# Local attention: values as the stationary operand, two heads' probabilities moving, and the division put off to half a head pair

## The diff under test

The weighing takes the values (128 keys x 64) as the stationary operand and streams the transposed, undivided probabilities of two heads at once (256 columns), once for every two steps and not for each step; the result comes out with the head's 64 features on the partitions. ScalarE copies it straight to `mixed` in two copies of 64x128, and nothing of it is turned. For every half of a head pair (4 blocks, 8 steps) VectorE takes the 8 inverse sums, spreads each over 64 columns of a 128x512 tile, TensorE turns that tile in four transposes, and VectorE multiplies 128x512 of `mixed` by it. The sinks' exponentials are taken for four blocks and one head at a time. The probabilities have three buffers for two, and those that wait for finished results wait for the multiplied halves.

```diff
-        wstat = sb("wstat", [P, 5, 8], F32, R_AT + 19 * KB)
+        wstat = sb("wstat", [P, 5, 16], F32, R_AT + 35 * KB)
+        wprobs = sb("wprobs", [P, 3, 3 * P], F32, R_AT + 30 * KB)
+        inverses = sb("inverses", [P, HALF], F32, R_AT + 36 * KB)
+        wprobsT = sb("wprobsT", [P, 2, 2, 3 * P], F32, R_AT + 24 * KB)
...
+        def sums_at(j):
+            return AUX[:, 0, :] if j == 2 * KT - 1 else G[:, j // 2 % 2, HALF:S]
...
-                        pe.wait_ge(s["oc"], (p - 1) * NBLK)
+                        pe.wait_ge(s["os"], 4 * (p - 1))
...
                         pe.wait_ge(s["pc"], v)
                     k0, k1 = key_blocks(v)
                     for t in range(k1 - k0):
-                        tr = pe.transpose(AUX[:, 2, t * P:(t + 1) * P], probs[:, v % 2, t * P:(t + 1) * P], ident)
+                        tr = pe.transpose(AUX[:, 2, t * P:(t + 1) * P], wprobs[:, v % 3, t * P:(t + 1) * P], ident)
                     tr.then_inc(s["pt"], 1)
-                def weigh(v):
-                    p, h = v // 16, v % 2
-                    pe.wait_ge(s["pc"], v + 1)
-                    if h == 0 and v:
-                        pe.wait_ge(s["os"], v // 2)
-                    k0, k1 = key_blocks(v)
-                    for t in range(k1 - k0):
-                        mm = pe.matmul(AUX[:, 3, h * HD:(h + 1) * HD], probsT[:, v % 2, t * P:(t + 1) * P],
-                                       vals[:, k0 + t, p // 2 * HD:(p // 2 + 1) * HD], start=(t == 0), stop=(k0 + t == k1 - 1))
-                    mm.then_inc(s["pv"], 1)
-
-                def turn_result(n):
+                def weigh(n):
                     p = n // NBLK
-                    pe.wait_ge(s["os"], n + 1)
+                    pe.wait_ge(s["pc"], 2 * n + 2)
                     if n:
                         pe.wait_ge(s["oc"], n)
-                    if n % NBLK == 0:
+                    k0, k1 = key_blocks(2 * n)
+                    for t in range(k1 - k0):
+                        mm = pe.matmul(AUX[0:HD, 3, 0:2 * P], vals[:, k0 + t, p // 2 * HD:(p // 2 + 1) * HD],
+                                       wprobsT[:, n % 2, :, t * P:(t + 1) * P], start=(t == 0), stop=(k0 + t == k1 - 1))
+                    mm.then_inc(s["pv"], 1)
+                def turn_sums(j):
+                    p, c = j // 2, j % 2
+                    if j == 2 * KT - 1:
+                        pe.wait_ge(s["pr"], U - 1)
+                    elif c == 0:
                         pe.wait_ge(evac["act"], 3 + BASE["q"]["act"] + p)
-                    pe.transpose(G[:, p % 2, 512:512 + P], O_sb[:, n % 2, :], ident).then_inc(s["ot"], 1)
+                    pe.wait_ge(s["os"], 2 * j + 1)
+                    for i in range(NBLK // 2):
+                        tr = pe.transpose(sums_at(j)[:, i * P:(i + 1) * P], inverses[:, i * P:(i + 1) * P], ident)
+                    tr.then_inc(s["ot"], 1)
                 def beside(p, u):
                     for n, q in parts_at.get(16 * p + u, ()):
...
                         if u == 4:
                             psum_waits("wo_mixed0", 0, 0)
+                            pe.wait_ge(s["os"], 4 * (KT - 1))
                         job_part(u - 4, START["wo_mixed0"], 0, Hhi, Hlo, (early_lo, 0))
                 scores(0)
...
                         scores(v + 2)
                     beside(v // 16, v % 16)
                     turn(v)
-                    if v >= 3 and v % 2:
-                        turn_result((v - 3) // 2)
-                    if v:
-                        weigh(v - 1)
-                weigh(U - 1)
-                turn_result(U // 2 - 1)
+                    if v and v % 2 == 0:
+                        weigh(v // 2 - 1)
+                    if v > 8 and v % 8 == 1:
+                        turn_sums(v // 8 - 1)
+                weigh(U // 2 - 1)
+                turn_sums(2 * KT - 1)
             def project_out(l):
                 name, ready = f"wo_mixed{l}", mixed_ready(l)
-                pe.wait_ge(*((attns["am"]["oc"], 2 * MEM_HEADS * NBLK) if l else (attns["aw"]["oc"], KT * NBLK)))
-                if l == 0:
+                if l:
+                    pe.wait_ge(attns["am"]["oc"], 2 * MEM_HEADS * NBLK)
+                else:
+                    pe.wait_ge(attns["aw"]["pr"], 2 * NBLK * KT)
+                    pe.wait_ge(attns["aw"]["os"], 4 * KT - 2)
                     psum_waits(name, 1, 1)
                     for q in range(12):
...
                 queries_high(0, 0)
                 def exp(v):
-                    if v >= 2:
-                        act.wait_ge(s["pt"], v - 1)
-                    if v >= 8:
-                        act.wait_ge(s["os"], (v - 8) // 2 + 1)
                     wait_apart(act, s["mx"], v + 1)
-                    t = slice(v % 8, v % 8 + 1)
-                    negm = wstat[:, 1, t]
-                    act.activation(wstat[:, 3, t], vcol("sinks", v // 16 * 2 + v % 2), ACT.Exp, bias=negm)
-                    e = probs[:, v % 2, 0:width(v)]
-                    act.activation(e, e, ACT.Exp, bias=negm, scale=SINK_SCALE, accum_out=wstat[:, 2, t])\
+                    t, e = slice(v % 16, v % 16 + 1), wprobs[:, v % 3, 0:width(v)]
+                    act.activation(e, e, ACT.Exp, bias=wstat[:, 0, t], scale=SINK_SCALE, accum_out=wstat[:, 1, t])\
                        .then_inc(s["pr"], 1)
+                def sinks(j):
+                    act.wait_ge(s["mx"], 8 * j + 8)
+                    for h in range(2):
+                        slots = slice(j % 2 * 8 + h, j % 2 * 8 + 8, 2)
+                        sink = act.activation(wstat[:, 2, slots], wstat[:, 0, slots], ACT.Exp, bias=vcol("sinks", j // 2 * 2 + h))
+                    return sink
                 def copies(v):
+                    n, h = v // 2, v % 2
                     act.wait_ge(s["pt"], v + 1)
-                    if v >= 2:
-                        act.wait_ge(s["pv"], v - 1)
-                    act.copy(probsT[:, v % 2, 0:width(v)], AUX[:, 2, 0:width(v)]).then_inc(s["pc"], 1)
+                    if n >= 2:
+                        act.wait_ge(s["pv"], n - 1)
+                    act.copy(wprobsT[:, n % 2, h, 0:width(v)], AUX[:, 2, 0:width(v)]).then_inc(s["pc"], 1)
                 def result(n):
                     p, b = n // NBLK, n % NBLK
-                    wait_apart(act, s["ot"], n + 1)
-                    act.copy(mixed[:, p, b * P:(b + 1) * P], G[:, p % 2, 512:512 + P]).then_inc(s["oc"], 1)
+                    wait_apart(act, s["pv"], n + 1)
+                    for h in range(2):
+                        copied = act.copy(mixed[h * HD:(h + 1) * HD, p, b * P:(b + 1) * P], AUX[0:HD, 3, h * P:(h + 1) * P])
+                    copied.then_inc(s["oc"], 1)
                 exp(0)
                 for v in range(U):
                     p, u = v // 16, v % 16
                     if v + 1 < U:
+                        if v % 8 == 7:
+                            sinks(v // 8)
                         exp(v + 1)
+                    else:
+                        sinks(v // 8).then_inc(s["pr"], 1)
                     copies(v)
                     if v >= 3 and v % 2:
                         result((v - 3) // 2)
...
+                        act.wait_ge(s["os"], 4 * (EARLY + 1))
-                        act.wait_ge(s["oc"], (u // 2 + 1) * NBLK)
+                        act.wait_ge(s["os"], 4 * (u // 2 + 1))
-                    act.wait_ge(attns["aw"]["oc"], KT * NBLK)
+                    act.wait_ge(attns["aw"]["os"], 4 * KT)
...
                 heads(0, 0)
                 def peak(v):
-                    t, p, b, h = slice(v % 8, v % 8 + 1), v // 16, v % 16 // 2, v % 2
-                    mx, negm = wstat[:, 0, t], wstat[:, 1, t]
-                    if v >= 2:
-                        dve.wait_ge(s["pt"], v - 1)
+                    t, p, b, h = slice(v % 16, v % 16 + 1), v // 16, v % 16 // 2, v % 2
+                    mx, negm = wstat[:, 4, t], wstat[:, 0, t]
+                    if v >= 3:
+                        dve.wait_ge(s["pt"], v - 2)
                     wait_apart(dve, s["sc"], v + 1)
                     mask = wmask[:, P:] if b == 0 else wmask[:, 0:width(v)]
-                    chain.link(dve.tensor_tensor_reduce(probs[:, v % 2, 0:width(v)], scored(p % 2, v, width(v)), mask,
+                    chain.link(dve.tensor_tensor_reduce(wprobs[:, v % 3, 0:width(v)], scored(p % 2, v, width(v)), mask,
                                                         1.0, -3e38, ALU.add, ALU.max, mx))
                     sink = neg_sinks[:, 2 * p + h:2 * p + h + 1]
                     dve.tensor_scalar(negm, mx, -SINK_SCALE, sink, ALU.mult, ALU.min).then_inc(s["mx"], 1)
-                def scale_out(n):
-                    dve.wait_ge(s["pr"], 2 * n + 2)
-                    t = slice(2 * n % 8, 2 * n % 8 + 2)
-                    total, inv = wstat[:, 2, t], wstat[:, 4, t]
-                    chain.link(dve.tensor_tensor(total, total, wstat[:, 3, t], ALU.add))
```

(30 more changed lines are left out.)

## The program it belongs to

```python
def window_gqa(q, k, v, sinks):
    ...
    scores = jnp.einsum('bnqhgd,bnkhd->bnhgqk', qb, kb,
                        preferred_element_type=jnp.float32) * (ATTN_HEAD_DIM ** -0.5)
    ...
    scores = jnp.where(mask[None, :, None, None], scores, NEG)
    s = sinks.astype(jnp.float32).reshape(ATTN_KV_HEADS, ATTN_GROUP)[None, None, :, :, None, None]
    m = jnp.maximum(jnp.max(scores, axis=-1, keepdims=True), s)
    p = jnp.exp(scores - m)
    probs = p / (jnp.sum(p, axis=-1, keepdims=True) + jnp.exp(s - m))
    out = jnp.einsum('bnhgqk,bnkhd->bnqhgd', probs.astype(v.dtype), vb)
    return out.reshape(B, S, Q_W)
```

## Baseline

| what | value |
|---|---|
| median of three runs | 3335.5 us |
| the profiled execution, its own time | 3338.16 us |
| its span in the profile | 3336.4 us |
| TensorE busy over the span | 3263.4 us (98%) |
| VectorE, ScalarE busy over the span | 2042.4 us (61%), 1517.2 us (45%) |
| the attention's 128 steps, start to end | about 218 to 494 us |
| TensorE, VectorE, ScalarE busy in 218 to 250 us (32 us) | 27.45, 25.09, 19.99 us; granted clock 0.92 |
| the same in 284 to 317 us (33 us, 16 steps) | 32.60, 23.66, 22.32 us; granted clock 1.00 |
| the same in 416 to 460 us (44 us) | 40.71, 31.82, 29.01 us; granted clock 1.00 |
| the same in 460 to 494 us (34 us) | 32.34, 23.31, 24.70 us; granted clock 0.85 |
| sum of TensorE's busy time in 218 to 494 us (276 us) | 264.44 us |

### Profiler output for the unedited kernel

One profiled execution on the slowest core, in us unless ns is written; L12 is line 12 of the kernel. 1 busy time (PEld: TensorE's weight loads), 2 busy tenths in 40 slices (PEclk: granted clock), 3 DMA queues, 4 the chain that ended last, 5 costly groups with the idle time before them and its releaser, 6 DMA issues.

```text
span 3336.4 us, 43242 instructions
## 1 busy us (share of the span) xinstructions
PE 3263.4 (98%) x15426; PEld 2684.3 (80%) x15426; DVE 2042.4 (61%) x2598; ACT 1517.2 (45%) x2700; POOL 1519.6 (46%) x1073
## 2 busy tenths in 40 slices
PE   8999999999999999999999999999999999999999
PEld 7778888888888887778888888888788888767887
DVE  6666771854444476885285444448868668766455
ACT  6446660544444445774154444445555455433011
POOL 1121114457777740024345777774734444434340
PEclk9999999999999999999999999999999999999999
DMA  6010012334444439831242323334455555555241
GB/s 220 20 45 17 18 41 89 145 120 161 155 151 166 175 139 228 202 80 51 89 145 90 112 101 105 110 114 141 139 168 190 186 170 177 174 174 183 94 151 64
DMA packets 128574, 425.56 MB, mean 128 GB/s; under 512 B 12384, under 2 KB 16992, under 8 KB 111232
## 3 DMA queue, kind: packets, MB, share of 16 engines
q1 hardware_dynamic: 109248, 319.73, 28.3%
q0 software_dynamic: 6992, 54.53, 6.0%
q10 hardware_dynamic: 12144, 48.83, 4.0%
HBM read 382.93 MB, written 93.32 MB: 143 GB/s over the span
## 4 chain that ended last, share of the span: by engine, by line
PE 80%; DVE 8%; ACT 4%; issue 4%; POOL 2%; DMA 1%; ACTq 0%; DVEq 0%; SPq 0%; POOLq 0%
PE G L1276 21%; PE AUX L1683 13%; PE G L2016 11%; PE G L1746 11%; PE G L1770 4%; PE G L2075 3%; PE G L1515 2%; PE AUX L1577 2%; PE AUX L1796 2%; PE AUX L1908 2%; PE AUX L1644 1%; POOL slot_lo L1046 1%; PE AUX L1567 1%; PE G L1398 1%; PE AUX L1557 1%
## 5 line engine op out<-in xcount | busy, mean ns | idle before, releaser
L1201 POOL TENSOR_TENSOR cell_lo<-pair_raw,cell_hi 128x512 fp32r<-128x512 f32 x182 | 287.5, 1582 | 386.2 <-ACT cell_hi L2878 385.7
L997 POOL CAST whi<-wraw 128x1024 fp32r<-128x1024 f32 (+1 forms) x69 | 70.8, 1026 | 578.3 <-PE G L1276 236.7
L1276 PE MATMUL G<-Hhi,whi 128*128 128x512 f32 x720 | 295.1, 410 | 5.5 <-DVE Hlo L3445 2.8
L1276 PE MATMUL G<-Hhi,wlo 128*128 128x512 f32 x720 | 281.5, 391 | 0.0
L1276 PE MATMUL G<-Hlo,whi 128*128 128x512 f32 x720 | 281.3, 391 | 0.0
L1046 POOL TENSOR_TENSOR slot_lo<-raw_even,slot_hi 128x512 fp32r<-128x512 f32 x156 | 207.6, 1332 | 114.8 <-ACT slot_hi L2461 113.2
L1046 POOL TENSOR_TENSOR slot_lo<-raw_odd,slot_hi 128x512 fp32r<-128x512 f32 x156 | 204.8, 1316 | 102.7 <-ACT slot_hi L2461 102.7
L3669 DVE TENSOR_TENSOR X<-G,X 128x1024 f32<-128x1024 f32 x120 | 146.7, 1223 | 142.6 <-PE G L1746 142.6
L2016 PE MATMUL G<-Hhi,cell_hi 128*128 128x512 f32 x520 | 213.2, 410 | 13.4 <-DVE ya L4010 7.7
L2016 PE MATMUL G<-Hhi,cell_lo 128*128 128x512 f32 x520 | 203.9, 392 | 0.0
L2016 PE MATMUL G<-Hlo,cell_hi 128*128 128x512 f32 x520 | 203.9, 392 | 0.0
(11 more groups left out here) (606 smaller groups left out, 9531.0 us busy)
## 6 DMA issues: line engine op xcount, KB each, us to landing
wraw<-wjobs SPq DMA_DIRECT2D x96, 512.0 KB, 3.6
b_hi<-operand_tiles SPq DMA_DIRECT2D x60, 512.0 KB, 6.4
b_lo<-operand_tiles SPq DMA_DIRECT2D x60, 512.0 KB, 7.0
sum_blocks<-pair_blocks POOLq DMA_DIRECT2D x13, 2048.0 KB, 10.0
pair_raw<-sum_blocks SPq DMA_DIRECT2D x104, 256.0 KB, 2.6
Hhi<-operand_tiles SPq DMA_DIRECT2D x52, 512.0 KB, 6.5
Hlo<-operand_tiles SPq DMA_DIRECT2D x52, 512.0 KB, 8.0
pair_raw<-pair_blocks SPq DMA_DIRECT2D x78, 256.0 KB, 3.5
```

Of the source, the lines that this page charges most:

```text
L1201: pool.tensor_tensor(cell_lo[n % 3][:], pair_raw[n % 8][:], cell_hi[n % 3][:], ALU.subtract).then_inc(m_lo, 1)
L1276: mm = pe.matmul(G[:, par if psum is None else psum, cols], w[:, par, k, :], x[:, k, cols], start=(i == 0 and j == 0), stop=(i == kt - 1 a ...
```

## Expected

TensorE was taken to bound the attention. Gains of 5.5 us (pairs of steps), 5 us (divided-result wait) and 3 us (first steps, end), less 2 us, made 11.5, taken as 11 us: 3324.5 us, range 3317 to 3331 us.

## Timing with the edit

The kernel needs nearly the same time, 0.19% more.

The changed kernel takes 3341.34 us (median of 20 runs, 3339.23 to 3344.71) beside 3334.99 us for the kernel before: a ratio of 1.0019, with a 95% interval of 1.0012 to 1.0026. It is slower, by about 6 us, where 3324.5 us were forecast.

What follows compares the result with a forecast made beforehand.

Steps and rivals of the forecast that it cites:

- the price of a pair of steps: TensorE's time for weighing two steps in the attention: 1.4 or 0.9 us before, 1.29 or 0.86 us after, saving about 5.5 us.
- The pace: TensorE's streaming time in the weighing: 0.215 us for 256 float32 columns, from 1.72 us for four matmuls of 512 columns.
- load-paced instructions were only exchanged for column-paced ones: In the weighing, most of the apparent halving of instructions is only this exchange; about 5.5 us is saved.
- the sum: All gains and costs added: 5.5 + 5 + 3 - 2 = 11.5 us, taken as 11 us faster.
- The multiplication of 128x512: VectorE's multiplication of results by turned inverses in the attention, taken as about 0.7 us each, 16 times.
- The wait for the divided result: TensorE's wait in the attention, 4.2 us in 210 us, would go: about 5 us saved in all.
- an output projection that waits for a multiplied half: A cost set against the gains: the output projection waiting for a multiplied half, 1 us.
- The first steps: In the attention's first steps VectorE loses small divisions and waits less for a probability buffer: 2 us gained.
- The end: At the attention's end the output projection no longer waits for the last copied result: 1 us gained.
- The way to the other side that was named: TensorE waiting 1.2 us for masked scores 16 times loses 19 us: about 3343 us; slower by over 0.2% had chance 0.06.

## Afterwards

### Why the prediction was wrong

The forecast was 3324.5 us, 11 us faster; the kernel became about 6 us slower (3341.34 beside 3334.99 us).

**The main cause: the weighing changes the width of TensorE's stationary operand.** The values as weights are 64 columns wide, all the work around them is 128 wide. At each change the next weights aren't loaded under the running matmuls: in the weighing shown, the weight loads sat idle 0.17 us on the way in and 0.39 us on the way out. With the weights taken 128 columns wide, and nothing else of TensorE's work changed, the kernel took 3329.54 us, 11.8 us less; with each 64-column weighing but the last broken in two groups, with no instruction more, it took 3358.09 us, 16.75 us more; broken in two at 128 columns it took 3328.86 us, as much as unbroken.

**The step that failed** is the price of a pair of steps. The prediction let the weighing of two heads cost the streaming of its columns, 1.29 us with three tiles or 0.86 us with two, where 1.4 or 0.9 us were paid before, and so saved about 0.1 us a pair. The pace was right (216 ns for 256 columns, 215 ns expected), and so was the remark that load-paced instructions were only exchanged for column-paced ones. But the sum took the weighing as if it began and ended for free. From projection to projection, two steps with three tiles took 1.582 + 1.775 = 3.357 us before and 0.903 + 2.542 = 3.445 us after (medians over the third to the sixth round of 16 steps, worked out from starts); 128 columns wide they take 0.910 + 2.205 = 3.115 us. The first figure holds the turning of one result; the other two hold none, as the turning of the inverses falls into two other steps of a round (1.349 for 0.903 us), which makes 0.11 us for each of the round's eight pairs. With that, a pair saved 3.357 - 3.115 - 0.11 = 0.13 us at 128 columns, as much as the forecast price gives (1.42 - 1.29), and lost 0.20 us at 64: the borders cost 0.33 us there, a term that the sum put at nothing without a reason. Before the change all of TensorE's rows in the attention are 128*128, which is itself what should have been seen.

**Where the time went**, in the profiled executions of before and after (each stretch from the copy of transposed probabilities that begins it to the one that begins the next, the last one to the last copy):

| stretch | before | after | 128 columns |
|---|---|---|---|
| first 16 steps | 34.25 us | 30.15 us | 29.54 us |
| middle 80 steps | 164.58 us | 170.74 us | 159.91 us |
| last 32 steps | 69.07 us | 71.62 us | 70.24 us |

The changed kernel gains 4.1 us, then loses 6.2 and 2.6 us. In the middle 80 steps the width costs 170.74 - 159.91 = 10.8 us, or 0.27 us for each of 40 weighings. In the other 48 steps, where TensorE also waits for others, it costs only 2.0 us more.

**What was right.** TensorE does set the pace: in a round of 16 steps it is busy 34.20 of 34.20 us after the change. The multiplication of 128x512 costs 0.68 us, as taken. The wait for the divided result was sized at 5 us; over the whole attention it was 5.6 us, and it is gone. Against it the sum set 1 us, for an output projection that waits for a multiplied half; in the changed kernel TensorE waits 3.0 us for the spread inverses and 1.0 us at the end, shown below. The lines of the first two waits (who waited for whom: us in total, times, longest us; 215 to 500 us), before and after:

```profile
PE G L1588 <- DVE O_sb L3324: 5.6, 11, 1.4
```

```profile
PE G L1597 <- DVE inverses L3344: 3.0, 2, 2.7
```

**The first steps** gained 4.1 us where 2 us were given, but not for the reason given, that VectorE loses work and waits less. TensorE's idle time in them fell only from 4.98 to 3.85 us (34.25 - 29.27 and 30.14 - 26.29); its waits for the copies of the transposed probabilities are 3.4 us in both. The other 3.0 us are TensorE's own busy time. In the profiled execution before, TensorE was granted half its clock (1.2 of 2.4 GHz) for 10.2 us there (mean 0.85 in the round), after it had been busy for 4.91 of 8.66 us; after the change it had the full clock throughout. How much of the 3.0 us is the clock no run separates.

**The end** gained nothing, where 1 us was given: from the last step's transposes to the next projection matmul it is 2.71 us before (491.42 to 494.13) and 2.74 us after (493.37 to 496.11). The final wait for a divided result was replaced by one for the place in PSUM of the result before, which ScalarE is still copying. The timeline of the changed kernel's matmuls shows it in brackets:

```profile
493.37 0.38 PE L1574 MATMUL AUX<-cst,wprobs 128*128 128x128 f32 x2
494.72 1.05 PE L1584 MATMUL AUX<-wprobsT,vals 128*64 128x256 f32 x4 [0.98 <-ACT mixed L2398]
495.70 0.66 PE L1597 MATMUL AUX<-cst,inverses 128*128 128x128 f32 x4
496.11 0.47 PE L1283 MATMUL G<-Hhi,whi 128*128 128x512 f32 x1
```

**The way to the other side that was named**, TensorE waiting 1.2 us for masked scores 16 times because VectorE spreads and multiplies beside its rotations, gave nearly the measured time (3343 us) for a reason that the trace doesn't show: from the third to the sixth round TensorE's matmuls wait for nothing. That the number came close is chance.

**What the change is worth without the change of width**: 3329.54 beside 3335.85 us, 6.3 us, where the sum made it 11. The executions of the table differ by more, 8.2 us: the middle 80 steps give 4.7 us and the first 16 steps 4.7 us, these perhaps in part by the clock; the last 32 steps, in which projections of another kind and the splitting of results come in, take 1.2 us back. TensorE waits for spread inverses there, 3.7 us once in that kernel. The rest of that stretch wasn't taken apart.

### What to carry to other kernels

Swapping the stationary and the moving operand is priced by the pace of columns or weight loads and, besides, by whether the stationary operand keeps the width of the work before and after it. Where a narrow operand stands between full ones, look for weight loads that start together with their matmul and were idle for "issue". If a neighbour's columns can fill the operand to full width, it can pay: here the unused half of the result added no time that shows, and each narrow group cost 0.27 us when 63 were added; making all 64 wide gave back 11.8 us, 0.18 us each, and 0.27 us each in the middle 80 steps.

### What the runs showed that had not been expected

The spreading of the inverse sums, a copy of 128x512 on VectorE, takes 0.43 us in ten of its 16 executions, in which GpSimd had nothing under way, but 0.93 us five times and 2.23 us once. Each of these six times GpSimd was at work on a conversion or subtraction of weights, and the copy ended about 0.3 us after that instruction. The longest is the one that TensorE waited for, in the changed kernel's timeline:

```profile
459.12 2.34 POOL L1006 TENSOR_TENSOR wlo<-wraw,whi 128x1024 fp32r<-128x1024 f32 x1
...
459.51 2.23 DVE L3344 COPY inverses<-wstat 128x512 f32<-128x512 f32 x1
...
461.80 1.12 PE L1597 MATMUL G<-cst,inverses 128*128 128x128 f32 x4 [2.65 <-DVE inverses L3344]
```

The Trainium skill, SBUF — State Buffer, Terms, describes a port pair that VectorE and GpSimd share and that one of them holds for a whole instruction. The trace agrees with it: the copy of 2.23 us ended at 461.74 us, just behind GpSimd's subtraction (461.46 us). TensorE waited 2.65 us for it, at the start of the last 16 steps. The copy was 1.8 us longer than alone, so at most that much of the wait is the collision's; no run took it away. From 461.36 to 464.77 us, after TensorE had been busy for 1.42 of 3.64 us, the granted clock was half too.
